# Two transformer blocks on one core: order of the first loads, halves in the last unit, and the place of a split in the conv stage

### What is the reference?

```python
def first_block(x, ...):
    proj = rms_norm(x, norm_mix_w) @ w_in            # att and linear-attention parts
    ...
    x = x + jnp.concatenate([y_a, y_g], axis=-1) @ w_out
    h = rms_norm(x, norm_ffn_w)
    u = causal_depthwise_conv(h @ w_ffn_up, w_ffn_conv, b_ffn_conv)
    u_gate, u_val = jnp.split(u, 2, axis=-1)          # 5632 each
    x = x + (jax.nn.gelu(u_gate) * u_val) @ w_ffn_down
    g = jax.nn.sigmoid(rms_norm(x, norm_ple_w) @ w_ple_gate)
    x = x + g * (p @ w_ple_proj)
    return rms_norm(x, final_norm_w)

def second_block(x, ...):
    ...
    x = x + (jax.nn.silu(h2 @ w_gate) * (h2 @ w_up)) @ w_down
    gate = jax.nn.sigmoid(rms_norm_2(x, g_ple) @ w_ple_gate + b_ple_gate)
    return x + (p @ w_ple_proj) * gate
```

### Which lines change?

SyncE loads one unit behind each quarter of x, in place of all x and then four units. The turns of x are placed one in a slot, slots -4 to -1 on ScalarE and VectorE; TensorE does two ahead of the first product, and one behind each of units 0 and 1. In the conv stage, the high part of the inner activations (f_split, ScalarE) moves from j = 2 to 1, and from 10 to 9 in the tail, and the low part (f_rest, VectorE) from 3 to 2, and from 11 to 10 in the tail. The last unit is multiplied for tokens 0 to 127 first and then for 128 to 255; product with the gate, addition and store of the last output quarter follow in these halves, the store in SyncE's queue.

```diff
         for n in range(NG):
-            then(-4 + n // 2, "turn", n)
+            then(n - 4, "turn_first", n)
+            then(n - 2, "turn_first_pe", n)
             then(-1 + n // 2, "square_first", n)
...
-            for n in range(NG):
-                sp.dma_start(xc(n), x_dram[:, :, N * n:N * n + N]).then_inc(x_in[n], 16)
...
-            load_units(0, RAW)
+            for n in range(NG):
+                sp.dma_start(xc(n), x_dram[:, :, N * n:N * n + N]).then_inc(x_in[n], 16)
+                load_units(n, n + 1)
...
-            sp.wait_ge(out_stored, 16 * NG)
+            n = NG - 1
+            for m in range(M):
+                sp.wait_ge(x_fresh, 2 * NG + n + 1 + m)
+                sp.dma_start(out_dram[:, m, N * n:N * n + N], xc(n)[:, m, :]).then_inc(last_stored, 16)
+            sp.wait_ge(out_stored, 16 * (NG - 1))
+            sp.wait_ge(last_stored, 16 * M)
...
-                        if j == 2:
+                        if j == 1:
                             f_split(0, i)
...
-                tail = {0: lambda: conv_first(last - 1, 1), 2: lambda: f_split(0, last - 1),
+                tail = {0: lambda: conv_first(last - 1, 1), 1: lambda: f_split(0, last - 1),
...
-                        10: lambda: f_split(0, last, KU)}
+                        9: lambda: f_split(0, last, KU)}
...
                         if j == 2:
+                            f_rest(0, i)
                             conv_tables(i + 1)
-                        if j == 3:
-                            f_rest(0, i)
...
-                tail = {2: lambda: conv_tables(last), 3: lambda: f_rest(0, last - 1),
-                        5: lambda: conv_rest(last, 0), 11: lambda: f_rest(0, last, KU)}
+                tail = {2: lambda: f_rest(0, last - 1), 3: lambda: conv_tables(last),
+                        5: lambda: conv_rest(last, 0), 10: lambda: f_rest(0, last, KU)}
...
+            def ple_add_last(g, n):
+                v.wait_ge(sig_done, NG + n + 1)
+                for m in range(M):
+                    v.wait_ge(last_half, m + 1)
+                    own.order()
+                    s = acc_free if m == M - 1 else vec_step
+                    v.tensor_tensor(ple_t[:, m, :], acc[:, g % 2, m, :], ple_t[:, m, :], ALU.mult).then_inc(s, 1)
+                    did(s) if s is vec_step else freed(g)
+                    own.order()
+                    v.tensor_tensor(xc(n)[:, m, :], ple_t[:, m, :], xc(n)[:, m, :], ALU.add).then_inc(x_fresh, 1)
+                    did(x_fresh)
...
+                if u == UNITS - 1:
+                    xh, xl = act_hi[d.act], act_lo[d.act]
+                    for m in range(M):
+                        c = slice(P * m, P * m + P)
+                        for k in range(d.nk):
...
+                            pe.matmul(o, xh[:, d.k0 + k, c], wh, start=k == 0, stop=False, skip_group_check=True)
+                            pe.matmul(o, xh[:, d.k0 + k, c], wl, start=False, stop=False, skip_group_check=True)
+                            mm = pe.matmul(o, xl[:, d.k0 + k, c], wh, start=False, stop=k == d.nk - 1,
+                                           skip_group_check=True)
+                        mm.then_inc(last_half, 1)
+                    return
...
-            for n in range(NG):
+            for n in range(NG - 1):
                 pool.wait_ge(x_fresh, 2 * NG + n + 1)
                 pool.dma_start(out_dram[:, :, N * n:N * n + N], xc(n)).then_inc(out_stored, 16)
```

More of the change, by code:

```diff
@@ L268, in build_two_blocks @@
         tab_in, ret_tab_in, out_stored = sem("tab_in"), sem("ret_tab_in"), sem("out_stored")
+        last_half, last_stored = sem("last_half"), sem("last_stored")
         BASE2 = 10752
@@ L847, in ret_out @@
                 step(ACT.Square, half_k[h], fours(aux23), og_sq)
-            tasks = dict(turn=turn, square_first=square_first, square_x=square_x, scores=scores, probs_turn=probs_turn, weigh=weigh,
+            tasks = dict(turn=turn, turn_first=turn, square_first=square_first, square_x=square_x, scores=scores, probs_turn=probs_turn, weigh=weigh,
                          gate_logits=gate_logits, gate_sums=gate_sums, gla_scores=gla_scores,
@@ L1305, in ple_gate @@
                     did(s) if s is vec_step else freed(g)
+            def ple_add_last(g, n):
[9 more added lines that the diff above has]
+                    did(x_fresh)
             def ple_add(g, n, b):
+                if b and n == NG - 1:
+                    ple_add_last(g, n)
+                    return
                 v.wait_ge(sig_done, NG * b + n + 1)
@@ L1424, in ret_out @@
                         did(s)
-            tasks = dict(turn=turn, norm_sums=norm_sums, norm_diag=norm_diag, norm_row=norm_row,
+            tasks = dict(turn=turn, turn_first=turn, norm_sums=norm_sums, norm_diag=norm_diag, norm_row=norm_row,
                          tables=tables, gate_logs=gate_logs, decay=decay, rope_in=rope_in, final_sums=final_sums, evac=evac,
@@ L1495, in multiply @@
                 pe.wait_ge(lo_done, u + 1)
+                if u == UNITS - 1:
[3 more added lines that the diff above has]
+                        for k in range(d.nk):
+                            cols = slice(N * k, N * k + N)
+                            wh, wl = w_hi[:, u % SPL, cols], w_lo[:, u % SPL, cols]
+                            o = acc[:, d.group % 2, m, :]
+                            pe.matmul(o, xh[:, d.k0 + k, c], wh, start=k == 0, stop=False, skip_group_check=True)
[3 more added lines that the diff above has]
+                        mm.then_inc(last_half, 1)
+                    return
                 for k in range(d.nk):
@@ L1762, in ffn @@
                             tasks[name](*args)
-            tasks = dict(turn=turn, norm_row=norm_row, tables=tables, scores=scores, probs_turn=probs_turn, weigh=weigh,
+            tasks = dict(turn=turn, turn_first_pe=turn, norm_row=norm_row, tables=tables, scores=scores, probs_turn=probs_turn, weigh=weigh,
                          gate_logits=gate_logits, gate_sums=gate_sums, gla_scores=gla_scores,
```

### Where does the old version spend its time?

How to read it: one execution, slowest core, us unless ns; L and a number is a source line. 1 busy time by engine, 2 the same in 40 slices (tenths; PEclk the granted TensorE clock), 3 DMA queues, 4 the chain that set the end, 5 groups by cost and what they waited for, 6 DMA issues and landing times.

```text
span 2548.0 us, 29992 instructions
## 1 busy us (share of the span) xinstructions
PE 2525.8 (99%) x12124; PEld 2110.8 (83%) x12124; DVE 1480.0 (58%) x1240; ACT 1107.6 (43%) x1022; POOL 41.8 (2%) x57
## 2 busy tenths in 40 slices
PE   8999999999999999999999999999999999999998
PEld 8988778888888888888888888888888888888887
DVE  4556555566656556666676656554555555555565
ACT  4345434544444444455544443344333333333352
POOL 0000000000000000000000000000000000000000
PEclk9999999999999999999999999999999999999999
DMA  7555465555555555554655565655555555555553
GB/s 263 178 161 170 149 219 184 182 194 183 183 187 190 184 192 184 183 180 165 235 190 182 166 194 187 219 189 190 190 193 186 195 184 197 188 191 190 189 189 109
DMA packets 237957, 476.62 MB, mean 187 GB/s; under 512 B 9959, under 2 KB 10535, under 8 KB 237111
## 3 DMA queue, kind: packets, MB, share of 16 engines
q1 hardware_dynamic: 234102, 459.72, 54.5%
q0 software_dynamic: 3744, 15.77, 1.8%
q10 hardware_dynamic: 32, 0.01, 0.0%
HBM read 471.28 MB, written 4.19 MB: 187 GB/s over the span
## 4 chain that ended last, share of the span: by engine, by line
PE 97%; issue 1%; DVE 1%; DMA 0%; ACT 0%; SPq 0%; POOLq 0%; POOL 0%; ACTq 0%; DVEq 0%
PE acc L1485 87%; PE acc L1478 6%; PE aux L1508 1%; PE aux L1700 1%; DMA raw<-in_w_in 0%; PE aux L1710 0%; PE aux L1571 0%; PE aux L1552 0%; PE aux L1650 0%; PE aux L1544 0%; PE aux L1543 0%; PE aux L1610 0%; PE aux L1635 0%; PE aux L1640 0%; ACT w_hi L596 0%
## 5 line engine op out<-in xcount | busy, mean ns | idle before, releaser
L1485 PE MATMUL acc<-w_hi,act_hi 128*128 128x512 f32 x3296 | 1293.4, 392 | 2.8 <-DVE act_lo L1201 1.9
L1485 PE MATMUL acc<-w_hi,act_lo 128*128 128x512 f32 x3296 | 1284.0, 390 | 0.0
L1485 PE MATMUL acc<-w_lo,act_hi 128*128 128x512 f32 x3296 | 1283.4, 389 | 0.0
L1485 PEld LDWEIGHTS acc<-w_hi,act_hi 128*128 128x128 f32 x3296 | 619.1, 188 | 134.6 <-issue 7.0
L1485 PEld LDWEIGHTS acc<-w_hi,act_lo 128*128 128x128 f32 x3296 | 619.0, 188 | 129.8
L878 DVE TENSOR_TENSOR w_lo<-raw,w_hi 128x2048 fp32r<-128x2048 f32 x216 | 495.0, 2292 | 395.8 <-ACT w_hi L602 395.8
L1485 PEld LDWEIGHTS acc<-w_lo,act_hi 128*128 128x128 f32 x3296 | 619.4, 188 | 125.6
L873 DVE TENSOR_TENSOR w_lo<-raw,w_hi 128x2048 fp32r<-128x2048 f32 (+2 forms) x225 | 504.6, 2245 | 371.0 <-ACT w_hi L596 371.0
L602 ACT ACTIVATE w_hi<-raw 128x2048 fp32r<-128x2048 f32 x216 | 414.3, 1918 | 697.6 <-PE acc L1485 697.6
L596 ACT ACTIVATE w_hi<-raw 128x2048 fp32r<-128x2048 f32 (+2 forms) x225 | 422.7, 1879 | 672.0 <-PE acc L1485 595.7
L1209 DVE TENSOR_TENSOR mem<-acc,mem 128x1024 f32<-128x1024 f32 x80 | 98.0, 1225 | 117.8 <-PE acc L1485 117.6
(11 more groups left out here) (154 smaller groups left out, 809.5 us busy)
## 6 DMA issues: line engine op xcount, KB each, us to landing
raw<-in_w_in SPq DMA_DIRECT2D x104, 1024.0 KB, 5.2
raw<-in_w_ffn_up SPq DMA_DIRECT2D x88, 1024.0 KB, 5.0
raw<-in_w_ffn_down SPq DMA_DIRECT2D x44, 1024.0 KB, 5.0
raw<-in_w_gate SPq DMA_DIRECT2D x44, 1024.0 KB, 5.1
raw<-in_w_up SPq DMA_DIRECT2D x44, 1024.0 KB, 5.2
raw<-in_w_down SPq DMA_DIRECT2D x44, 1024.0 KB, 5.0
raw<-in_w_ple_gate SPq DMA_DIRECT2D x32, 1024.0 KB, 5.1
raw<-in_w_out SPq DMA_DIRECT2D x16, 1024.0 KB, 5.0
```

The lines of the kernel that those rows point to most:

```text
L1485: mm = pe.matmul(acc[:, s, m, 0:width], x[:, k, c], w, start=start and n == 0, stop=stop and n == 2, skip_group_check=True)
```

### How long did it take before?

| what | value |
|---|---|
| time, median of 3 runs | 2548.52 us (2548.03 to 2550.57) |
| profiled execution, its own time | 2550.26 us |
| its span | 2548.0 us |
| PE (TensorE) busy | 2525.8 us, 99% |
| DVE (VectorE) busy | 1480.0 us, 58% |
| ACT (ScalarE) busy | 1107.6 us, 43% |
| DMA | 476.62 MB, mean 187 GB/s |
| chain of work that ended last | PE 97%, issue 1%, DVE 1% |

### What happened to the run time?

The changed kernel takes 2539.57 us (median of 6 runs, 2538.53 to 2539.80); the kernel before, measured beside it, 2549.43 us (6 runs, 2548.03 to 2550.57).

The account below looks back on a forecast made before the run. TensorE, busy 99% of the span, was taken to set the time (bound 2543.4 us). Start 1.8, conv stage 1.9 and end 1.5 sum to 5.2 us saved, so 2543.3 us, from 2540.5 to 2546.0.

Parts of the forecast that it names:

- In the nine rounds TensorE never waits, so nothing is won: Conv stage, nine rounds: TensorE has no wait there, so moving the split one unit earlier was to save nothing.
- The wait goes: 1.9 us: Conv stage: TensorE's one wait, for VectorE's low half of the inner activations, was to vanish, saving 1.9 us.
- The start, forecast at 1.8 us: Start: first product 4.0 us earlier, less 1.7 us for transposes and a 0.5 us wait; net 1.8 us saved.
- the first product: Start: with its weights queued behind the first quarter of x, it was to start near 13.6 us, 4.0 us earlier.
- The transposes between products: Start: 16 transposes, before in idle time, now stand between products at full clock and were to cost 1.7 us.
- The late fourth unit: Start: a 0.5 us wait was allowed, unit unnamed, as ScalarE's turns, squares and splits run close to TensorE.
- The end, forecast at 1.5 us: End: SyncE's queue and a last transfer of 256 KB behind the last addition were to save 1.5 us together.
- the queue: End: storing through SyncE's queue was to save GpSimd's 0.73 us.
- the smaller last transfer: End: 256 KB behind the last addition was to save half of a transfer of about 1.5 us.
- The way to a slower kernel: Nine rounds: ScalarE, waiting one block earlier, delays the next weight split, 1 us each, giving 2552.3 us; slower had chance 0.05.

### Why the kernel became faster by more than forecast

The main cause is the place of the inner activations' split in the conv stage, where ScalarE's high part and VectorE's low part now come one unit of products earlier: it brings 7.0 of the 10.4 us between the two profiled spans, where the forecast had 1.9. With that move in the nine rounds alone the kernel took 2546.18 us against 2549.71, and with the move of the last step alone 2546.31 us; each is 3.5 us in the traces. The rest is 2.2 us at the end and 1.1 us at the start. The median times differ by 9.9 us; the two profiled executions by 10.4.

**"In the nine rounds TensorE never waits, so nothing is won": wrong, and the largest miss.** The list of waits has none there, but in each round the first "down" product (the first that multiplies the inner activations) started 0.27 us late, right behind the end of VectorE's low part of the inner activations (632.33 and 632.46 us in one round), and the products behind it lost 0.13 us more. Together this is about 0.39 us a round (period 67.49 us before, 67.10 after), 3.5 us in nine. The wait was hidden since a product's row is 0.39 us long while products follow one another every 0.227 us: the engine can start up to 0.16 us late with no idle time between rows. Here 0.10 us was left between them, which the chain of the profile has as "issue" and the list of waits leaves out. The Trainium skill, in "Perfetto Trace Analysis", section on the Tensor Engine instruction, says that a matmul's end is estimated from its size and not observed. That fits these rows, each of which overlaps the next by 0.16 us, so that a row's end doesn't tell when the engine could have gone on. The period of the loop would have shown the loss before: 12 units at 5.45 and two groups of transposes at 0.87 make 67.1 us, and the round took 67.49.

**"The wait goes: 1.9 us": right in what goes, wrong in its price.** The stage's tail got 3.5 us shorter. In the kernel before, the granted clock fell to half (1.2 in place of 2.4 GHz) just behind the wait and products stayed twice as far apart as usual from 1152.0 to 1155.5 us: 7 products started between 1152 and 1155 us, where 15 start at full clock. Before the fall TensorE had been idle for 1.9 us. With eight useless products put into that same wait, all waits kept, the clock stayed at 1.00 and the 48 products behind took 11.19 us in place of 12.78. So in the profiled executions the wait cost 1.9 us itself and 1.6 us through the clock. The times suggest that the clock didn't fall in every execution: the lowest time with the filled wait is 2547.60 us and that of the kernel before 2547.89, while the highest are 2549.42 and 2551.75. The Trainium skill, in "TensorE: Matmul & The Clock Gate", section on what is actually happening, states that the array runs at 1.2 GHz by default and that activity releases it to 2.4; both levels are in the kernel before's trace, and with the wait filled the clock stayed at the higher one, though the result of those products was never read.

**The start, forecast at 1.8 us, brought 1.1.** The mechanism was right: the first product came 3.5 us earlier (forecast 4.0; the first quarter of x was turned from 6.21 us on in place of 5.76, and from 6.47 with the start alone changed, where six traces with the old start spread from 5.40 to 6.22, so whether the new order makes it late is open). From ScalarE's start on the weights to the first product it is 4.4 us in both kernels. The transposes between products cost 1.7 us, as forecast: 16 of them take 1.74 us there, where the first 16 took 3.36 us in idle time. The late fourth unit cost 0.4 us (forecast 0.5): the low part of its weights stood in a chain behind the last turn of x. One term stood in no sum of the forecast: the first products start 0.21 us apart in place of 0.12, and this stretch cost 2.6 us where it had cost 2.3, by the excess of the units over 5.75 us each. That difference may be chance, since the same excess was 1.8 to 2.9 us in six traces with the old start. With the start alone changed the kernel took 2547.81 us against 2549.75. One reading of the forecast was off and did no harm: it had x in at 10.33 us and the first megabyte of weights 2.9 us later, but 10.33 us is the length of GpSimd's idle time, which ended at 10.79 us, so that the weights took 2.4 us; ScalarE was busy longer than that.

**The end, forecast at 1.5 us, brought 2.2.** The mis-sized term is the queue. The forecast gave 0.73 us, the length of GpSimd's issue, to it and 0.75 us to the smaller last transfer, half of an assumed 1.5 us. In fact a whole 512 KB store moved to SyncE's queue, with no halves, left 6.18 us from the last product's start to the end, against 8.31 before and 6.09 with halves: 2.13 us from the queue, and 0.09 us from the halves, which is within the 0.1 us to which a span is given. The halves lose above what they win below: VectorE's four half operations last 2.94 us (2531.75 to 2534.69) where two whole ones lasted 2.48 (2540.18 to 2542.66), and they couldn't start much earlier since the sigmoid ends near the last product, as the forecast said. The Trainium skill, in "DMA: Bandwidth & Descriptors", section "SWDGE vs HWDGE vs iDMA", says that stores issued from GpSimd have their descriptors computed in software and that SyncE's path has the faster setup. In the traces SyncE's issue starts 0.03 us behind VectorE's last operation and lasts 0.38 us, GpSimd's 0.30 and 0.73 us; that agrees, but it is 0.6 us only. From the issue's end to the end of the span it is 2.8 us with SyncE and 4.3 us with GpSimd, for the same 512 KB, and what makes up these 1.5 us no run took apart.

**The way to a slower kernel didn't happen.** It was that ScalarE, waiting for the product of the inner activations one block earlier, would hold up the next weight split, at 1 us a round. It does wait, 0.69 us in one round, and ends the high part at 623.26 us; the next split, at 625.03, is still released by TensorE with 1.77 us to spare.

What stays open: why the products behind a late one lose 0.13 us more at full clock. It shows in every round of the kernel before and behind the filled wait, and no run took it apart. That the idle gap brings the half clock rests on eight traces, one of each kernel: in the five that kept the gap idle the clock fell behind it, at once or up to 1.2 us later, and in the three that removed or filled it it didn't; its price of 1.6 us is from the one that filled it. In how many executions it falls is open.

### What carries over to other kernels?

Check a loop's period against the sum of its parts at their undisturbed pitch before trusting an empty list of waits: an operand late by a few tenths of a microsecond shows in little or no idle time of TensorE, and here it cost 0.39 us in each of nine rounds. Price a wait of TensorE together with the clock behind it: in the profiled execution 1.9 us of wait cost 3.5. And a last store is best issued where its path is shortest before it is cut into pieces: the queue brought 2.1 us, the pieces 0.1.

### What did the runs show of the hardware?

- In all five traces with an idle gap of 1.9 us on TensorE in the tail of the conv stage, eight of the products behind it (3.4 us) ran at half the granted clock; gaps as short as those in the rounds (0.1 us) were not followed by it, nor was the same gap when it was filled with products whose result nobody reads.
- A 512 KB store that ends a kernel took 2.1 us less through SyncE's queue than through GpSimd's: 0.6 us up to the end of the issue (0.41 against 1.03 us behind the last addition), 1.5 us behind it.
- VectorE needs 0.69 us for 512 columns and 1.23 us for 1024 of the same operation, so that two halves last 0.15 us more than the whole.
